# First mixer's values: two of eight k tiles multiplied in the first two steps, their sums parked in SBUF, and a ring of 14 slots

## What was changed

The piece `va` 0, which holds the weights of A's values for k tiles 0 and 1, becomes the third piece of the stream, x 0 comes ahead of `p1` 0, and x 1 and `asc` 1 come ahead of `p1` 1. In steps 0 and 1 TensorE first multiplies these values into banks 4 to 7, and runs the usual products of the step only into banks 2, 3, 1 and 0. At the end of step 1 ScalarE and VectorE copy the four sums of values to a new buffer `vp` (128 x 2048 float32), and the products of k tiles 0 and 1 for banks 4 to 7 run after that. The two rounds of `project_va` for k tiles 0 and 1 are gone; rounds 2 to 7 stand in units 0, 2, 2, 4, 6 and 6. The parked sums are added at the end: VectorE adds two of the four tiles as it evacuates them, GpSimd the other two after ScalarE's copies. The ring has 14 slots in place of 16, which makes room for `vp`. Two low halves of `va` go to GpSimd as before, now those of pieces 2 and 3. At the start c comes in two rows issued by ScalarE's queue instead of one by SyncE's, and its two halves are copied by ScalarE and VectorE; the first matmuls no longer wait for one semaphore shared with the column constants.

```diff
--- before.py
+++ after.py
@@ -55,7 +55,7 @@
 PC = 1024
-NRAW = 16
+NRAW = 14
 EARLY = 8
@@ -68,20 +68,23 @@
-    STREAM += [("ash", 0), ("asc", 0), ("p1", 0), ("x", 0)] if not _k else [("ash", _k), ("p1", _k)]
-    if _k % 2:
-        STREAM += [("x", (_k + 1) // 2)]
-    if _k:
-        STREAM += [("asc", _k)]
+    if _k == 0:
+        STREAM += [("ash", 0), ("asc", 0), ("va", 0), ("x", 0), ("p1", 0)]
+    elif _k == 1:
+        STREAM += [("ash", 1), ("asc", 1), ("x", 1), ("p1", 1)]
+    else:
+        STREAM += [("ash", _k), ("p1", _k)] + [("x", (_k + 1) // 2)] * (_k % 2) + [("asc", _k)]
 STREAM += [("ka", m) for m in range(2)] + [("q", k) for k in range(KT)]
 for _m in range(4):
-    STREAM += [("va", _m), ("w1", 2 * _m), ("w1", 2 * _m + 1)] + [("gate", g) for g in ((), (0, 1), (2, 3, 4), (5, 6, 7))[_m]]
+    STREAM += [("va", _m + 1)] * (_m < 3) + [("w1", 2 * _m), ("w1", 2 * _m + 1)]
+    STREAM += [("gate", g) for g in ((), (0, 1), (2, 3, 4), (5, 6, 7))[_m]]
 STREAM += [("z", k) for k in range(KT)] + [("wo", r) for r in range(KT)]
...
 SPLIT_NO = {u: n for n, u in enumerate(SPLIT)}
-KA, VA = ([n for n, u in enumerate(SPLIT) if u[0] == kind] for kind in ("ka", "va"))
+P1, KA, VA = ([n for n, u in enumerate(SPLIT) if u[0] == kind] for kind in ("p1", "ka", "va"))
+VA_ROUNDS = {0: (2,), 2: (3, 4), 4: (5,), 6: (6, 7)}
@@ -98,7 +101,7 @@
-    return n in VA[1:3]
+    return n in VA[2:4]
@@ -152,6 +155,7 @@
         vb = sb("vb", NT * 256)
+        vp = sb("vp", NT * SEQ)
@@ -196,7 +200,7 @@
         gacc = c_bc
-        c_row = pt[0:1, 5 * SEQ:5 * SEQ + D]
+        c_rows = [pt[HD * half:HD * half + 1, 5 * SEQ:5 * SEQ + SEQ] for half in range(2)]
         hid_rows = h_full[:, 0:2 * CMP_HID]
@@ -241,7 +245,7 @@
-        small_in, c_in, gbw_sem, late_in = (sem(n) for n in ("small_in", "c_in", "gbw_in", "late_in"))
+        small_in, consts_in, c_in, gbw_sem, late_in = (sem(n) for n in ("small_in", "consts_in", "c_in", "gbw_in", "late_in"))
         raw_in = [sem(f"raw_in{b}") for b in range(NRAW)]
@@ -260,7 +264,8 @@
             sem(n) for n in ("w1_used", "hid_set", "ht_done", "he_set", "hs_set", "c2_done", "kch_set", "kcl_set", "vc_set"))
-        va_done, va_act, va_dve = sem("va_done"), sem("va_act"), sem("va_dve")
+        va_done, va_act, va_pool, va_dve = (sem(n) for n in ("va_done", "va_act", "va_pool", "va_dve"))
+        vp_done, vp_act, vp_dve = (sem(n) for n in ("vp_done", "vp_act", "vp_dve"))
         gate_scaled, gate_used, gate_done, g1_set = (sem(n) for n in ("gate_scaled", "gate_used", "gate_done", "g1_set"))
@@ -307,7 +312,7 @@
-        group_end = {KT - 1: (p1_done, 8), KA[0]: (ka_done, 1), KA[1]: (ka_done, 2), VA[3]: (va_done, NT)}
+        group_end = {P1[-1]: (p1_done, 8), KA[0]: (ka_done, 1), KA[1]: (ka_done, 2), VA[3]: (va_done, NT)}
@@ -396,8 +401,6 @@
             after_q = PLACE["q", 7] + 1
-            sp.dma_start(c_row.rearrange("p (a b) -> p a b", a=16), crow.rearrange("(a b) -> a b", a=16)[None])\
-                .then_inc(c_in, 16)
             for n in range(after_q):
@@ -477,23 +480,30 @@
             bias_copy(0)
-            split_lo(VA[1])
...
             split_lo(VA[2])
+            split_lo(VA[3])
             gate_sums(1)
...
                 gate_sums(m)
+            for t in range(2):
+                pool.wait_ge(va_act, t + 1)
+                nc.gpsimd.tensor_tensor(va[:, t, :], va[:, t, :], vp[:, SEQ * t:SEQ * t + SEQ], ALU.add)\
+                    .then_inc(va_pool, 1)
...
         def _(act):
+            for half in range(2):
+                act.dma_start(c_rows[half].rearrange("p (a b) -> p a b", a=16),
+                              crow[SEQ * half:SEQ * half + SEQ].rearrange("(a b) -> a b", a=16)[None]).then_inc(c_in, 16)
             act.dma_start(cols[:, :], cols_in).then_inc(small_in, 16)
-            act.dma_start(pt[0:CONST_ROWS, 0:TROW + 16], consts).then_inc(small_in, 16)
+            act.dma_start(pt[0:CONST_ROWS, 0:TROW + 16], consts).then_inc(consts_in, 16)
@@ -568,11 +578,16 @@
-            for half in range(2):
-                act.wait_ge(c_mm, half + 1)
-                nc.scalar.activation(c_bc[:, 512 * half:512 * half + 512], bank(C_BANK + half), ACT.Copy).then_inc(cb_set, 1)
+            act.wait_ge(c_mm, 2)
+            nc.scalar.activation(c_bc[:, 0:512], bank(C_BANK), ACT.Copy).then_inc(cb_set, 1)
+            def values_early(t):
+                act.wait_ge(vp_done, t + 1)
+                nc.scalar.activation(vp[:, SEQ * t:SEQ * t + SEQ], bank(4 + t), ACT.Copy).then_inc(vp_act, 1)
+
+            split_hi(VA[0])
             for k in range(KT):
-                split_hi(k)
+                if k >= 2:
+                    split_hi(P1[k])
                 piece, at = input_at(k)
@@ -580,6 +595,11 @@
                 scaled(h_full[:, SEQ * (k % 2):SEQ * (k % 2) + SEQ], src, k).then_inc(hf_set, 1)
+                if k < 2:
+                    split_hi(P1[k])
+                if k == 1:
+                    for t in range(2):
+                        values_early(t)
             split_hi(KA[0])
@@ -590,14 +610,14 @@
             bias_rows(act, 0)
-            split_hi(VA[0])
+            split_hi(VA[1])
             queries_y()
...
             bias_copy(0)
-            hi_at = {0: (VA[1],), 2: (VA[2],), 4: (VA[3],)}
+            hi_at = {0: (VA[2],), 2: (VA[3],)}
             for i in range(NU):
@@ -665,18 +685,26 @@
             link(nc.vector.memset(eps, LN_EPS))
-            dve.wait_ge(small_in, 32)
+            dve.wait_ge(small_in, 16)
             link(nc.vector.tensor_scalar(b1, b_sc, 1.0, None, ALU.add))
-            dve.wait_ge(cb_set, 2)
+            dve.wait_ge(c_mm, 2)
+            link(nc.vector.tensor_copy(c_bc[:, 512:1024], bank(C_BANK + 1)))
+            dve.wait_ge(cb_set, 1)
             for k in range(KT):
                 ada(k, 0)
-                if k:
-                    split_lo(k)
+                if k >= 2:
+                    split_lo(P1[k])
                 ada(k, 1)
                 if k == 0:
-                    split_lo(k)
+                    split_lo(VA[0])
                     dve.wait_ge(row_mm, 1)
                     nc.vector.tensor_copy(trow, ps[0:16, 0:TROW]).then_inc(row_set, 1)
+                if k < 2:
+                    split_lo(P1[k])
+                if k == 1:
+                    for t in range(2, NT):
+                        dve.wait_ge(vp_done, t + 1)
+                        nc.vector.tensor_copy(vp[:, SEQ * t:SEQ * t + SEQ], bank(4 + t)).then_inc(vp_dve, 1)
@@ -710,7 +738,7 @@
             blocks_of(1)
-            split_lo(VA[0])
+            split_lo(VA[1])
@@ -788,7 +816,8 @@
                         dve.wait_ge(va_done, t + 1)
-                        nc.vector.tensor_copy(va[:, t, :], bank(VA_BANK[t])).then_inc(va_dve, 1)
+                        nc.vector.tensor_tensor(va[:, t, :], bank(VA_BANK[t]), vp[:, SEQ * t:SEQ * t + SEQ], ALU.add)\
+                            .then_inc(va_dve, 1)
                 if i >= 7:
@@ -797,8 +826,6 @@
                     low(kc_lo[:, :], bank(C2_BANK, 0, CW), kc_hi[:, :], 0.5).then_inc(kcl_set, 1)
-                if i == 4:
-                    split_lo(VA[3])
                 if i < 7:
@@ -877,19 +904,19 @@
-            pe.wait_ge(c_in, 16)
+            pe.wait_ge(c_in, 32)
             for half in range(2):
-                mm(bank(C_BANK + half), ones[0:1, :], c_row[:, 512 * half:512 * half + 512], start=True, stop=True)\
+                mm(bank(C_BANK + half), ones[HD * half:HD * half + 1, :], c_rows[half], start=True, stop=True)\
                     .then_inc(c_mm, 1)
...
-            pe.wait_ge(small_in, 32)
+            pe.wait_ge(consts_in, 16)
             mm(ps[0:16, 0:512], rel, onehot[:, 0:512], start=True, stop=True)
...
-                w, h = part(which_w, k), (hhv, hlv)[which_h]
+                w, h = part(which_w, P1[k]), (hhv, hlv)[which_h]
                 if b in (4, 5):
@@ -899,28 +926,60 @@
-            for k in range(KT - 1):
+            def main(k, which_w, which_h, banks):
                 pe.wait_ge(hh_set, k + 1)
-                pe.wait_ge(hi_set, k + 1)
+                pe.wait_ge(hi_set, P1[k] + 1)
+                if which_w:
+                    lo_wait(pe, P1[k])
+                if which_h:
+                    pe.wait_ge(hl_set, k + 1)
+                for b in banks:
+                    first = k == 0 and not which_w and not which_h
+                    if first and b == 1:
+
+                        pe.wait_ge(row_set, 1)
+                    if first and 4 <= b <= 7:
+
+                        pe.wait_ge(*((vp_act, b - 3) if b < 6 else (vp_dve, b - 5)))
+                    ins = key_value_products(b, k, which_w, which_h, first, False)
+                return ins
+
+            def early_values(k, which_w, which_h):
+
+                pe.wait_ge(hh_set, k + 1)
+                pe.wait_ge(hi_set, VA[0] + 1)
+                if which_w:
+                    lo_wait(pe, VA[0])
+                if which_h:
```

(53 more changed lines are left out.)

## The computation

```python
shift, scl, gate = jnp.split(c @ w_ada + b_ada, 3, axis=-1)
h = x * (1 + scl[:, None]) + shift[:, None]                    # (512, 1024)
qa, ka, va, za, qb, kvb, gb, zb = jnp.split(h @ w_in, IN_OFFSETS, axis=-1)   # va: 512 columns
o_a = dilated_attention(heads(qa, H_A) * qscale, heads(ka, H_A), heads(va, H_A), rel_bias[:, :H_A].T)
k_c, v_c, k_s, v_s, k_w, v_w = [heads(t, G_B) for t in jnp.split(kvb, 6, axis=-1)]
kc = compress(k_c, cmp_pe[0], cmp_w1[0], cmp_w2[0])
vc = compress(v_c, cmp_pe[1], cmp_w1[1], cmp_w2[1])
o_b = nsa_attention(q_b, kc, vc, k_s, v_s, k_w, v_w, jax.nn.sigmoid(gb), tbl_b)
y = jnp.concatenate([o_a * jax.nn.silu(za), o_b * jax.nn.silu(zb)], axis=-1) @ w_out
return layer_norm(ALPHA * x + (1 + gate[:, None]) * y, ln_g, ln_b)
```

## Baseline

| | |
|---|---|
| device time, median of 3 runs | 160.51 us (160.15 to 161.59) |
| profiled execution: device time | 159.79 us |
| profiled execution: span of its slowest core (core 3) | 158.0 us |
| spans of the 8 cores | 155.8 to 158.0 us |
| mean granted TensorE clock of the cores | 0.976 to 0.995 |
| busy: TensorE (PE) | 146.7 us, 93% of the span |
| busy: VectorE (DVE), ScalarE (ACT), GpSimd (POOL) | 51%, 42%, 27% |
| moved by DMA | 41.80 MB, mean 265 GB/s |

### Profiler output for the unedited kernel

The page is one execution under the profiler, slowest core; times in us unless marked ns, Lnnn a source line. Parts: engine busy times, 40 slices in busy tenths (PEclk is TensorE's granted clock), DMA queues, the critical chain, the costliest instruction groups (busy, mean ns, idle before and its releaser), DMA issues.

```text
span 158.0 us, 2327 instructions; the slowest of 8 cores (155.8 to 158.0 us)
## 1 busy us (share of the span) xinstructions
PE 146.7 (93%) x884; PEld 102.9 (65%) x884; DVE 80.9 (51%) x148; ACT 65.8 (42%) x100; POOL 42.8 (27%) x37
## 2 busy tenths in 40 slices
PE   6997869999999999999999999999999999999930
PEld 4476558888888868873477676685764544475720
DVE  0067458648756654973015033409375963672083
ACT  3315264164256069012147229357399623245000
POOL 6504230340332030000040604707999500000000
PEclk9999968999999999999999999999999999999995
DMA  5999999999999999999968999999999999400002
GB/s 44 246 319 299 329 350 324 313 360 325 351 304 326 255 315 329 318 337 304 292 262 268 296 304 287 304 325 319 329 350 350 326 323 323 109 0 4 0 0 68
DMA packets 12672, 41.80 MB, mean 265 GB/s; under 512 B 1586, under 2 KB 2098, under 8 KB 12660
## 3 DMA queue, kind: packets, MB, share of 16 engines
q1 hardware_dynamic: 11876, 40.39, 80.4%
q10 hardware_dynamic: 784, 1.26, 3.3%
HBM read 41.34 MB, written 0.30 MB: 264 GB/s over the span
## 4 chain that ended last, share of the span: by engine, by line
PE 82%; DMA 8%; DVE 4%; SPq 3%; issue 1%; ACT 1%; DVEq 0%; ACTq 0%
PE ps L900 19%; PE ps L946 9%; DMA tb<-in_stream 8%; PE ps L863 8%; PE ps L896 7%; PE ps L865 7%; PE ps L864 7%; PE ps L1092 5%; PE ps L1038 4%; PE ps L1197 4%; PE ps L1055 2%; PE ps L998 2%; SPq L396 2%; PE ps L1069 1%; PE ps L1004 1%; DVE tb L662 1%
## 5 line engine op out<-in xcount | busy, mean ns | idle before, releaser
L464 POOL TENSOR_TENSOR h_lo<-h_full,h_hi 128x512 fp32r<-128x512 f32 x8 | 12.2, 1530 | 40.4 <-ACT h_full L569 40.4
L652 DVE TENSOR_TENSOR raw_lo<-raw,w_hi 128x1024 fp32r<-128x1024 f32 x9 | 11.8, 1308 | 15.8 <-ACT w_hi L501 15.8
L476 POOL TENSOR_TENSOR c_bc<-raw,c_bc 128x1024 f32<-128x1024 f32 x7 | 17.0, 2427 | 8.2 <-ACT raw L553 7.8
L946 PE MATMUL ps<-raw,ho 128*64 128x512 f32 x64 | 15.2, 602 | 0.0
L745 DVE CUSTOM_DVE_ANT_0 lg<-ps,tb 128x512 f32<-128x512 f32 x12 | 8.2, 689 | 13.3 <-PE ps L998 6.2
L515 ACT ACTIVATE lg<-lg,small 128x512 f32<-128x512 f32 x12 | 8.7, 721 | 13.8 <-DVE small L745 13.7
L501 ACT ACTIVATE w_hi<-raw 128x1024 fp32r<-128x1024 f32 x11 | 11.6, 1056 | 4.9 <-DMA raw<-in_stream 4.9
L900 PE MATMUL ps<-h_hi,w_hi 128*128 128x512 f32 x48 | 13.5, 420 | 0.0
L863 PE MATMUL ps<-w_hi,h_hi 128*128 128x512 f32 x32 | 13.2, 414 | 0.0
L900 PE MATMUL ps<-h_lo,w_hi 128*128 128x512 f32 x48 | 13.2, 393 | 0.0
L865 PE MATMUL ps<-w_hi,h_lo 128*128 128x512 f32 x32 | 12.5, 392 | 0.0
(11 more groups left out here) (177 smaller groups left out, 275.1 us busy)
## 6 DMA issues: line engine op xcount, KB each, us to landing
raw<-in_stream SPq DMA_DIRECT2D x66, 512.0 KB, 15.5
tb<-in_stream SPq DMA_DIRECT2D x4, 512.0 KB, 11.9
before_kt<-in_stream SPq DMA_DIRECT2D x3, 512.0 KB, 8.0
tb<-bias_rows ACTq DMA_DIRECT2D x4, 272.0 KB, 9.9
raw<-in_xlast SPq DMA_DIRECT2D x1, 512.0 KB, 16.4
before_kt<-in_stream SPq DMA_DIRECT2D x1, 256.0 KB, 9.7
tb<-in_xres SPq DMA_DIRECT2D x1, 256.0 KB, 9.7
tb<-in_ln_g SPq DMA_DIRECT2D x2, 128.0 KB, 7.6
```

The costliest lines, as they stand in the source:

```text
L464: nc.gpsimd.tensor_tensor(hlv[:, k, :], h_full[:, SEQ * (k % 2):SEQ * (k % 2) + SEQ], hhv[:, k, :].bitcast(F32), ALU.subtract).then_inc(hl ...
L476: nc.gpsimd.tensor_tensor(gacc[:, :], slot(PLACE["gate", m]), gacc[:, :], ALU.add).then_inc(gate_used, 1)
L652: nc.vector.tensor_tensor(part(1, n), src, part(0, n).bitcast(F32), ALU.subtract).then_inc(lo_dve, 1)
L946: ins = mm(bank(b)[OWN * half:OWN * half + OWN, :], HO[:, k, :], piece[:, 512 * half:512 * half + 512], start=k == 0, stop=k == KT - 1)
```

## Expected

TensorE was taken to bound the kernel past the first steps: 5.6 us saved in the attention units, less 2.0 us for a later first phase, gives 3.6, less 0.4 for late halves and shorter units; 157.3 us, range 155.8 to 160.2.

## On the chip

Change in run time: +3.7%.

The changed kernel took 165.93 us (165.06 to 166.44), the kernel before 160.33 us: a ratio of 1.037, 95% interval 1.030 to 1.044. The profiled execution took 165.06 us, and its slowest core (core 5) had a span of 163.3 us. The forecast was 157.3 us. A time given here is the median of all executions of a kernel, in some of which cores ran at a lower clock and took up to 20 us longer, while ranges, ratios and intervals are of the others alone.

What follows compares the result with a forecast made beforehand.

Steps and rivals of the forecast that it cites:

- the late stream would not be seen: Weight stream near 80 us: two fewer slots cost about 5 us of DMA time, yet later pieces land before use.
- the values fill idle time in the first steps: Steps 0 and 1: 5.6 us of moved products use about 4 us idle or slow clock; phase ends 2 us later.
- shorter units: Units 0 and 4 cover less of the softmax; with late low halves in the first steps, 0.4 us off the gain.
- The strongest way to a slower kernel: DMA gap and later first phase make `va`, `w1` or gate pieces late; ScalarE stalls the softmax: about 162.5 us.

## Afterwards

### Why the prediction was wrong

**The main cause.** The forecast was 157.3 us and the kernel took 165.93 us, because VectorE stood waiting for the 4 KB bias row of the gate, ahead of the evacuation of attention unit 11 that TensorE needed. The row is issued behind the whole stream of 512 KB pieces. With the row issued ahead of the last two `z` pieces and nothing else changed, the kernel took 159.14 us; with the row left where it was but waited for only after that evacuation, 159.87 us (both on a chip where the kernel before took 159.8 us, not 160.33). On the slowest core TensorE waited 3.7 us. From the turn of z (TensorE's transposition of the z rows, the last thing it does ahead of that wait) at 138.4 us to the end of the span 24.9 us passed, against 18.0 us (139.3 to 157.3) in the kernel with the early row. So 6.9 us were lost, of which some 3.2 are not the wait: they are what followed it, 7.05 us for the output products that took 5.64 before, 1.91 us for the gates' products that took 1.01, and so on, at a granted clock of 0.71 and then 0.50 (1.2 GHz).

The wait alone was not enough for a loss of this size: TensorE waited at this place on all eight cores, but the granted clock fell behind the wait only on cores 1, 3 and 5 (waits of 1.7, 4.3 and 3.7 us), and their spans are 161.9 to 163.3 us. On the other five the waits were 0.45 to 2.0 us, the clock stayed at 1.00 until at least 150 us, and the spans are 156.0 to 158.1 us. Core 4 waited 2.0 us and needed 19.9 us from the turn of z to its end, 1.9 more than 18.0; core 1 waited 1.7 us and needed 22.9, 4.9 more.

**Step that failed: the late stream would not be seen.** The change takes two of 16 slots from the ring through which the stream of weights runs. I had put that at 5 us of lost DMA time and wrote that the pieces behind it would still land ahead of their use. The lost time was about that: on the mean core the DMA engines idled 1.0 us of the 20 from 72 to 92 us before and 6.0 us after. And the large pieces did land in time. What I left out is everything that is not a piece: the row, issued at 125.7 us, landed at 140.8 us on the slowest core. All eight cores of the changed kernel waited for it, 0.8 to 4.6 us on VectorE. Before, VectorE came to it at 136.5 to 138.6 us without a wait on any core, while the DMA engines went idle between 133 and 139 us. By the trace's semaphore updates the row had landed 4.2 to 7.0 us before VectorE came to it, 5.7 us in the mean. The change took that slack from both ends: the row, issued as early as before (125.1 us in the mean, 125.5 before), landed 7.3 us later (138.9 us against 131.6), and VectorE asked 0.8 us earlier (136.5 us against 137.3). That leaves VectorE waiting 2.4 us in the mean. A ring of 14 slots in the kernel before, and nothing else, made the row land 3.7 us later: half of it, and not enough alone to use up the slack on more than two cores. The Trainium skill, in "DMA: Bandwidth & Descriptors", section "Queues, rings and completion order", says that descriptors are consumed in ring order on each DMA engine, and that SyncE's DMAs use one row of rings. This trace agrees: the 4 KB row needed 15.05 us from its issue to its landing, longer than the 11.8 us that the 512 KB pieces needed in the median, and longer than the 3.9 to 7.3 us that the row itself needed on the eight cores where it was issued ahead of the last ten of them.

**Step that was mis-sized: the values fill idle time in the first steps.** I took 5.6 us of products out of the attention units and put back only 2.0, as about 4 us of idle time and low clock in the first steps would be used. (The end of the first phase that I gave, 64.8 us, is 0.3 us more than 19.9 and 44.6 add up to.) The 5.6 was right: from the turn of the queries (their transposition, which ends the projections) to the scores of units 8 and 9 the mean core took 40.4 us before and 34.9 us after. The 2.0 was wrong. The turn of the queries came at 78.0 us before and 81.8 us after on the mean core, 3.8 us later. The reason is that I read the idle time on one core, the slowest, which had 2.27 us in one gap and a granted clock of 0.83, 0.50 and 0.82 from 20 to 26 us. Of the seven others one had the same (core 2, 2.11 us); in the mean the gaps of the first phase sum to 1.5 us, and to 0.3 us after the change. From its first product to its last the first phase took 49.5 us on that core, but 48.5 us on the mean core and 47.7 on the best, and with the change 52.1 us in the mean. So 5.6 us of products lengthened it by 3.6, and 2.0 us were used instead of about 4. Step 0 also started 0.2 us later (13.2 us against 13.0 in the mean). There was less to recover than the slowest core showed, and an execution's slowest core is likely to be one that lost much there.

**Step that was mis-sized: shorter units.** I took 0.4 us off the gain for late low halves and for units that cover less of the softmax. From the scores of units 8 and 9 to the turn of the hidden rows (the transposition that follows them) the mean core took 4.0 us before and 4.8 us after, in every version of the changed kernel. TensorE waits 0.8 us for the normalisation of unit 7 on VectorE, whose one instruction of 128 x 512 (L795) took 2.28 us where four others of the same line and shape take 0.55. These are VectorE and GpSimd in the changed kernel:

```profile
105.76 0.55 DVE L795 TENSOR_SCALAR lg<-lg,small 128x512 f32<-128x512 f32 x1
...
118.97 2.28 DVE L795 TENSOR_SCALAR lg<-lg,small 128x512 f32<-128x512 f32 x1
...
110.98 9.98 POOL L479 TENSOR_TENSOR c_bc<-raw,c_bc 128x1024 f32<-128x1024 f32 x4
```

GpSimd adds gate pieces without a pause up to 120.96 us, and VectorE's instruction ends at 121.25 us, just behind it. Before, unit 7's took 0.94 us. The eight cores of the changed kernel have 64 instructions of this line. The 37 that began while GpSimd ran nothing took 0.55 us; the 27 that began during one of its instructions took 0.75 to 2.30 us, and each ended 0.28 or 0.29 us after that instruction. So these rows say that VectorE was held up by GpSimd; no run here took GpSimd's work away to show that the 0.8 us go with it. The Trainium skill, in "Advanced Engine Details and Errata", section "VectorE Performance Modes", says that VectorE's second SBUF port is shared with GpSimd and that the two block each other when VectorE runs a two-port mode. The ends just named agree with the blocking; that VectorE ran in such a mode no row here shows.

**The sum with the parts as measured.** 5.5 us saved in the units, less 3.8 us in the first phase and 0.8 at unit 7, leaves 0.9 us. The spans of the kernel with the early row are 155.8 us in the mean of the cores, against 156.6 before: 0.8 us less. Its ratio of 0.997 (0.993 to 1.001) says the same: without the late row the change is worth 0.3%, which the interval does not tell from nothing, and with the late row it costs 3.7%.

**The strongest way to a slower kernel,** as I had named it, was that `va`, `w1` or gate pieces come late and stall the softmax, at 162.5 us. The stream was late as said there, but TensorE waited for none of those pieces, and the way to the 165.93 us was another. The late thing was a row of 4 KB that I had not listed.

**What stays open.** A ring of 14 slots alone made the kernel before 0.8% slower (0.5 to 1.1%); whether that goes through the row is not settled. Its slowest core did not lose its time at the row: TensorE did not wait there.

### What to carry to other kernels

Before a change that delays a transfer queue, list every transfer issued behind the large ones, with who waits for it and what stands behind that wait in the waiting engine's program order; look for the small ones first: here a bias row of 4 KB took 15.05 us to land behind the pieces issued ahead of it. Ask when such a row lands, not when it is issued, which was no later than before. Put waits for such rows behind the work that the bottleneck engine needs, or issue the row early: either one was worth about 6 us here. Take idle time that a change is to fill from the mean of all cores, not from the slowest, and reckon with a low clock behind a late stall: 3.7 us of waiting cost 6.9 us.

### What the runs showed of the hardware

- On the slowest core of the changed kernel a wait of 3.7 us of TensorE at 139 us cost 6.9 us in all: the granted clock was 0.71 from 142 to 146 us and 0.50 from 146 to 150 us, though TensorE was busy for 3.28 and 4.00 us of these 4. The length of the wait did not decide alone: after 1.7 us at the same place on core 1 the clock stood at 0.50 from 144 to 148 us, after 2.0 us on core 4 it stayed at 1.00.
- The first products of the changed kernel on core 5 also ran at the low clock, after 1.1 us of idle time: eight matmuls of 512 columns took 3.51 us in the chain where eight take 1.81 us a little later. On the seven other cores the clock stayed at 1.00 from 12 to 28 us.
- In the changed kernel a transfer of 4 KB took 15.05 us from issue to landing while pieces of 512 KB issued ahead of it kept the DMA engines at a share of 0.92 to 1.02. In the kernel before, with less of the stream left to move, the same transfer took 4.8 to 7.6 us on the eight cores.
- On the eight cores of the changed kernel VectorE's instruction on 128 x 512 float32 in the normalisation (L795) took 0.55 us when it began while GpSimd was idle, and 0.75 to 2.30 us when it began during an instruction of GpSimd, then ending 0.28 or 0.29 us after it.
